# Trading two half-unit buffers of rounded weights for an eighth slot in the ring of raw weights

### What does this kernel compute?

```python
mod = c_act @ w_ada[l] + b_ada[l]          # 2048 x 12288
shift1, scale1, gate1, shift2, scale2, gate2 = jnp.split(mod, N_MOD, axis=-1)
h = modulate(rms_norm(x, g_mix[l]), shift1, scale1)
proj = h @ w_in[l]                         # q, k, v, f_logit, u_g, v_g
...
attn = forgetting_attention(q, k, v, f_logit + b_f[l]).astype(x.dtype)
...
sgu = chunked_spatial_gating(u_g, v_g, g_sgu[l], w_s[l], b_s[l]).astype(x.dtype)
mix = jnp.concatenate([attn, sgu], axis=-1) @ w_out[l]
x = x + gate1[:, None, :] * mix
h2 = modulate(rms_norm(x, g_ffn[l]), shift2, scale2)
ff = jnp.square(jax.nn.relu(h2 @ w_ff1[l])) @ w_ff2[l]
x = x + gate2[:, None, :] * ff
```

### What was edited?

```diff
-RING = 7
-HALVES = 6
+RING = 8
+HALVES = 4
```

### What does the profiler show before the change?

One profiled execution on the slowest core, in us unless ns is written; L12 is line 12 of the kernel. 1 busy time (PEld: TensorE's weight loads), 2 busy tenths in 40 slices (PEclk: granted clock), 3 DMA queues, 4 the chain that ended last, 5 costly groups with the idle time before them and its releaser, 6 DMA issues.

```text
span 793.4 us, 7572 instructions; the slowest of 8 cores (787.7 to 793.4 us)
## 1 busy us (share of the span) xinstructions
PE 667.2 (84%) x2820; PEld 515.7 (65%) x2820; DVE 632.7 (80%) x646; ACT 434.6 (55%) x599; POOL 47.1 (6%) x38
## 2 busy tenths in 40 slices
PE   5348886879689999878789972999999999999997
PEld 2236765655466777655667762888776777767765
DVE  2769877877868988866899799887778878887876
ACT  5433223245543263254775756777677767766654
POOL 1000000000000000010000006010101111000000
PEclk9769899889789999988999985999999999999999
DMA  8999999998989999999999999999999999999992
GB/s 256 333 323 319 323 338 333 332 331 284 337 314 308 340 344 349 323 350 348 337 338 342 340 337 340 332 344 344 336 334 343 342 342 328 339 342 340 340 332 104
DMA packets 37367, 259.12 MB, mean 327 GB/s; under 512 B 4170, under 2 KB 4426, under 8 KB 6995
## 3 DMA queue, kind: packets, MB, share of 16 engines
q1 hardware_dynamic: 36900, 256.55, 96.1%
q10 hardware_dynamic: 432, 2.10, 0.7%
HBM read 258.11 MB, written 0.52 MB: 326 GB/s over the span
## 4 chain that ended last, share of the span: by engine, by line
PE 36%; DMA 33%; DVE 20%; ACT 7%; issue 2%; SPq 0%; POOL 0%; ACTq 0%; POOLq 0%
DMA raw<-in_stream 31%; PE bank L1075 11%; PE bank L1077 10%; PE bank L1076 10%; DVE w_lo L768 9%; DVE raw L776 8%; ACT w_hi L444 4%; DMA span<-in_span 2%; ACT sq L623 1%; PE bank L1285 1%; PE bank L1219 1%; PE bank L1157 1%; PE bank L1250 1%; PE bank L1269 0%; ACT xhat L452 0%
## 5 line engine op out<-in xcount | busy, mean ns | idle before, releaser
L768 DVE TENSOR_TENSOR w_lo<-raw,w_hi 128x1024 fp32r<-128x1024 f32 x304 | 360.1, 1228 | 100.5 <-ACT w_hi L444 99.0
L444 ACT ACTIVATE w_hi<-raw 128x1024 fp32r<-128x1024 f32 x304 | 304.8, 1051 | 156.1 <-DMA raw<-in_stream 151.2
L1075 PE MATMUL bank<-w_hi,h_hi 128*128 128x512 f32 x608 | 256.6, 422 | 98.4 <-DVE w_lo L768 90.9
L1076 PE MATMUL bank<-w_hi,h_lo 128*128 128x512 f32 x608 | 247.1, 406 | 0.0
L1077 PE MATMUL bank<-w_lo,h_hi 128*128 128x512 f32 x608 | 246.5, 405 | 0.0
L776 DVE SCALAR_TENSOR_TENSOR raw<-raw,c_row 128x2048 f32<-128x2048 f32 x88 | 204.2, 2335 | 19.8 <-DMA raw<-in_stream 19.5
L1075 PEld LDWEIGHTS bank<-w_hi,h_hi 128*128 128x128 f32 x608 | 120.4, 198 | 142.5 <-DVE w_lo L768 86.7
L1077 PEld LDWEIGHTS bank<-w_lo,h_hi 128*128 128x128 f32 x608 | 120.0, 197 | 27.4
L1076 PEld LDWEIGHTS bank<-w_hi,h_lo 128*128 128x128 f32 x608 | 120.9, 199 | 23.2
L1075 PE MATMUL bank<-w_hi,ff_hi 128*128 128x512 f32 x128 | 52.4, 409 | 5.3 <-DVE w_lo L768 5.2
L1077 PE MATMUL bank<-w_lo,ff_hi 128*128 128x512 f32 x128 | 50.0, 391 | 0.0
(11 more groups left out here) (147 smaller groups left out, 471.5 us busy)
## 6 DMA issues: line engine op xcount, KB each, us to landing
raw<-in_stream SPq DMA_DIRECT2D x232, 1024.0 KB, 15.8
raw<-in_stream SPq DMA_DIRECT2D x16, 512.0 KB, 15.0
x_tok<-in_x SPq DMA_DIRECT2D x4, 1024.0 KB, 11.6
x<-in_x_own ACTq DMA_DIRECT2D x1, 1024.0 KB, 19.2
ws<-in_w_s_t ACTq DMA_DIRECT2D x1, 512.0 KB, 10.1
bs<-in_b_s ACTq DMA_DIRECT2D x1, 512.0 KB, 14.0
out<-y SPq DMA_DIRECT2D x2, 256.0 KB, 8.8
vecs<-in_vecs SPq DMA_DIRECT2D x1, 65.0 KB, 19.9
```

What stands on the lines that cost most here:

```text
L444: act.activation(w_hi[:, half % HALVES, :, :], raw[:, SLOT[s], 2 * hf:2 * hf + 2, :], ACT.Copy).then_inc(w_rounded, 1)
L768: dve.tensor_tensor(w_lo[:, SLOT[s], 2 * hf:2 * hf + 2, :], raw[:, SLOT[s], 2 * hf:2 * hf + 2, :], w_hi[:, half % HALVES, :, :].bitcast(F3 ...
L1075: pe.matmul(dst, lhsT=hi, rhs=wh, start=start, stop=False)
L1076: pe.matmul(dst, lhsT=lo, rhs=wh, start=False, stop=False)
```

### What were the times without the change?

| | before |
|---|---|
| median of 3 runs | 797.05 us |
| profiled execution, its own time | 795.12 us |
| profiled execution, span of the slowest core (core 4) | 793.4 us |
| spans of the 8 cores | 787.7 to 793.4 us |
| TensorE busy | 667.2 us (84%) |
| VectorE busy | 632.7 us (80%) |
| ScalarE busy | 434.6 us (55%) |
| moved by DMA | 259.12 MB, mean 327 GB/s |
| chain that ended last | PE 36%, DMA 33%, DVE 20%, ACT 7% |

### What was expected?

The prediction took the stream of weights to bound the kernel. From 797.05 us it took 3.0 for the second gap and added about 1 for new VectorE and ScalarE waits: 795.0 us, range 789.5 to 801.

### What happened to the run time?

Faster: a run takes 0.5% less time than it did.

The change made the kernel faster by half a per cent. The median went from 797.13 to 792.51 us (20 runs each), and the ratio is 0.995 with a 95% interval of 0.993 to 0.9971. In a later series of runs, with the kernel before timed anew, the ratio was 0.997 (0.9937 to 1.0004).

A forecast was written before the change was run, and what follows sets the result against it.

The forecast's parts named there:

- a further slot brings nothing where the DMA share is 1.00: Between 600 and 700 us, at 339 GB/s, one more slot only queues a transfer behind a full queue.
- the slot can cover nearly all of either gap in the stream, 6 us at most: At 180 to 200 and 230 to 250 us, one 1 MB transfer, 3.1 us, covers nearly all of either gap.
- ScalarE's waits for TensorE before it rounds will grow: At the rounding, 4.8 us of waits grow, mostly harmlessly; new VectorE and ScalarE waits in the attention stages add about 1 us.
- The step that failed: Near 185 us, the later second Q0 rounding delays the value copies, putting some 2.7 us on TensorE.
- the first gap: Weight stream short at 180 to 200 us (274 and 299 GB/s); the slot's 3 us there is eaten by TensorE's wait.
- The second gap: Weight stream short at 230 to 250 us (296 and 280 GB/s); should close mostly, worth 3.0 us.
- the later small loads at the start and the longer ring cancel: At the start, the 17.43 us wait grows by up to 3 us; the extra slot carries the stream on as long.
- The way to a slower kernel: Late small loads and stalled value copies cost 3 us each, gap at 230 us stays: about 802 us; slower by over 0.3%: 0.24.

### Why was the prediction right, and where a step of it missed?

The main cause of the measured outcome is the eighth slot, at work before 260 us; what is shown of it is about half of the 4.6 us between the medians (797.13 and 792.51 us). With seven slots the DMA engines that carry the weights stood idle for 4.7 us between 160 and 260 us (mean of the cores), because TensorE was still working on the units in the slots; with eight they stood idle for 2.1 us, and in a second profile for 1.5 us. Over that stretch the kernel after moved 331 GB/s instead of 322, which at 340 GB/s is 2.5 us of stream. Taking the slot out again, with the four half buffers left, brought the gaps back (idle 5.8 us). Cores of that kernel took 784.8 us at a mean granted clock of 0.94 and 790.5 us at 0.91; with the change, on another chip, they took 782.5 and 786.5 us. On the same chip as that kernel, giving the eighth slot only to the units that stream before about 300 us made cores at 0.94 shorter by 2.8 us, and giving it only to those behind made them no shorter (0.9 us longer). Against the kernel before on the same chip, the change's cores at 0.94 were shorter by 1.7 us.

The other half is not explained. In the two profiles the kernel after also moved more at full DMA share (339.4 against 337.9 GB/s from 260 to 760 us, worth 2.2 us), and this is not the slot's doing, as seven slots with four half buffers moved 340.4 GB/s there. Whether it belongs to the chip, to the one profiled execution of the kernel before or to the half buffers is open. By the times of the slowest core the gain was smaller in the later runs: a ratio of 0.997 (0.9937 to 1.0004) for the change on one chip, and on another 0.9998 (0.9968 to 1.0029) with its small loads alone moved back. So the size of 0.5% is that of the first series.

- That a further slot brings nothing where the DMA share is 1.00: right. At 600 to 700 us the stream moved 339 GB/s before, 340 after, and 341 with seven slots and four half buffers (means of the cores). The Trainium skill, "HBM Reference", section "Specifications (TRN2)", puts a core's share of the memory at about 358 GB/s when both cores of a pair stream; these rows, with all eight cores streaming at full DMA share, stay some 5% under it.
- That the slot can cover nearly all of either gap in the stream, 6 us at most: right in kind, and within the bound. The eighth slot was worth 2.3 to 2.8 us at 0.94. With six slots instead of seven, half buffers untouched, cores at the same clock were longer by 5.1 us, so the slot before it was worth more.
- That ScalarE's waits for TensorE before it rounds will grow, mostly harmlessly, and cost about 1 us: the waits grew from 4.8 to 38.5 us, and with the half buffers alone changed the price was 0.6 ± 0.45 us by the spans at the same clock, though 0.44% (3.5 us) by the times. The sign is right; the size stays open between the two.
- The step that failed is this one: "That puts two roundings of 1.05 us and a copy, some 2.7 us, on TensorE near 185 us, which eats the slot's 3 us in the first gap." It supposed that before the change the second unit of the query weights (Q0), which follow the key and value weights (KV) in the stream, was rounded early, so that TensorE didn't wait for the value copies behind that rounding. It did. These are ScalarE's instructions in order of time (start, us, what, and idle time before them with its releaser), the last Q0 rounding and the value copies (`v_n`), on core 4 of the kernel before, then of the kernel after:

```profile
166.74 2.00 ACT L444 ACTIVATE w_hi<-raw 128x1024 fp32r<-128x1024 f32 x2 [11.88 <-DMA raw<-in_stream]
170.13 2.00 ACT L444 ACTIVATE w_hi<-raw 128x1024 fp32r<-128x1024 f32 x2 [1.39 <-DMA raw<-in_stream]
172.04 2.04 ACT L506 ACTIVATE v_n<-bank 128x512 f32<-128x512 f32 x4
```

```profile
165.02 2.01 ACT L444 ACTIVATE w_hi<-raw 128x1024 fp32r<-128x1024 f32 x2 [11.01 <-DMA raw<-in_stream]
169.81 2.00 ACT L444 ACTIVATE w_hi<-raw 128x1024 fp32r<-128x1024 f32 x2 [2.78 <-PE bank L1077]
171.72 2.04 ACT L506 ACTIVATE v_n<-bank 128x512 f32<-128x512 f32 x4
```

  The second rounding now does wait for TensorE, 2.78 us, as forecast. But before, it had waited for its data to land and began at 170.13 us, so the value copies already came at 172.04 us; now they come at 171.72 us. TensorE's wait for them on core 4, before and then after:

```profile
PE bank L1075 <- ACT v_n L506: 5.1, 1, 5.1
```

```profile
PE bank L1075 <- ACT v_n L506: 2.6, 1, 2.6
```

  Core 4 is the extreme one, and part of its fall is that TensorE, at a lower clock, came to this point 2.1 us later. On the other cores of the kernel before this wait was 1.8 to 3.5 us, with none on core 2; in the kernel after it is 2.64 us on all eight, and in its second profile 2.6 to 4.1 us. It also falls near 170 us, and not near 185 us. So the size of the new wait was forecast well (2.7 us), and what failed is that it was added: it took the place of a wait that was there, and its net cost was about nothing. With the half buffers alone changed, the first gap was no deeper than before (320 against 317 GB/s), and with the slot it closed, which the forecast had given up (180 to 200 us: 317 to 338 GB/s, mean of the cores).
- "The second gap, 3.0 us, should close mostly" (the one from 230 to 250 us): it closed by a third to a half, from 300 to 314 and 322 GB/s at 220 to 240 us. With the half buffers alone changed it was deeper, at 289 GB/s, so part of the slot's worth there went to pay for them. The forecast had read both gaps from one core and had them the wrong way round; the two misses partly cancelled in the sum, which came out at 795.0 us against 792.5 us, a gain of 2 us where 4.6 us were measured. That it came so near is luck in part, as about half of the measured gain is none of its terms.
- That the later small loads at the start and the longer ring cancel: right for the end, though ScalarE's wait grew by 4 us (17.43 to 21.40) and not by up to 3. With the small loads put back alone, in the kernel after, cores at the same clock took 782.1 us against 782.5 us (on another chip).
- The way to a slower kernel (late small loads and stalled value copies each at a full price of 3 us, the second gap left open) didn't come: the loads cost nothing at the end, and the stall of the copies replaced another. Its figure of 802 us was a rough one; 797.05 us and the two prices are 803 us.

### What carries over to other kernels?

Before charging a new wait to a point of the program, read from the trace what that point waits for now: if it already waits as long for something else, the new wait replaces the old one and costs nothing. A deeper ring pays where the stream's DMA share falls under 1; count that idle time on all cores and over the whole span, not on the slowest core alone. Going from six slots to seven paid more here (5.1 us) than from seven to eight (2.3 to 2.8 us). When the measure is the slowest of eight cores, compare core spans at equal clock as well: differences of 2 us stand out there that the times hide. They don't replace the times, which here showed 0.5%, 0.3% and nothing.

### What did the runs show of the hardware?

TensorE's granted clock had a level between its two: in the profile of the kernel after every core stood at 0.81 from 180 to 200 us, and in that of the kernel before cores 0 to 3 did and cores 4 to 7 stood at 1.00. Matmuls of 512 columns followed each other by 0.26 us at 0.81 (core 4, after) and by 0.23 us at 1.00 (core 4, before). Which cores and stretches got it differed from run to run: in the first series of the kernel after 93% of the cores had a mean clock of at most 0.925, in the later series 41%. The Trainium skill, "TensorE: Matmul & The Clock Gate", section "Seeing it yourself", tells of a peak-current limit that takes a whole die to 13/16 of the clock once three of its cores run dense matmuls. The trace agrees in the figure, 0.81, but not in the rest: in the later profile of the change, cores 6 and 7 stood at 0.81 from 180 to 200 us while cores 4 and 5 of the same die stood at 1.00, and with seven slots and four half buffers all eight cores stood at 1.00 from 180 to 190 us with TensorE busy throughout.

A core's span went with its mean clock: 784.2 us at 0.94 and 789.9 to 791.2 us at 0.91 in the kernel before, 782.5 and 786.5 us with the change. The step of some 6 to 7 us became 4 us, and 2 us in the first series of the kernel after (782.4 and 784.4 us, with only 10 cores at 0.94). One reading, argued only, is that a slower TensorE holds its slots longer, which an eighth slot covers. In the later series four of the five kernels with four half buffers had more of their cores at 0.925 or less (33, 33, 33 and 41%, the fifth 23%) than those with six (18, 26 and 23%). Whether the half buffers cause that, which would explain why they cost more by the times than by the spans, was not tried.
